# A two-layer diffusion trunk: the second layer's experts in blocks of 64 rows, with unsplit fp32 weights in two column groups

### What is the reference?

```python
def moe(h, router_w, router_bias, w1, w3, w2):          # h (256, 1024) in the second layer
    scores = sigmoid(h @ router_w)                        # 16 experts in 4 groups
    sel = scores + router_bias
    grp = argmax(sum of the two best sel of each group)
    idx = the two best sel of that group                  # top-2
    w_sel = scores[idx] / sum(scores[idx])
    y = 0
    for e in range(16):                                   # w1, w3 (1024, 512), w2 (512, 1024), all fp32
        he = silu(h @ w1[e]) * (h @ w3[e])
        y = y + gates[:, e:e + 1] * (he @ w2[e])
    return y
x = x + g2x * moe(modulate(rmsnorm(x, norm_g), sh2x, sc2x), ...)
return rmsnorm(x, final_g)
```

### What was edited?

The first layer's experts keep their code. The second layer's loop goes over 17 blocks of 64 rows: 16 experts and one further block for the first list that exceeds 64 rows; what is left after that goes to the overflow stage in blocks of 64. Weights are used as they land, as plain fp32, with 64 rows as the stationary operand: w1 and w3 write two column groups of one bank, and so do the two halves of w2's columns. Nine slots hold raw matrices: two are loaded from the output stage, three from the start of the norm stage, two at its end, one at the start of the expert stage and one after the logits.

```diff
+BLOCK, EXTRA = (P, P // 2), (0, 1)
...
+NARROW_AT = (RING + 2 * CH, upper(3), RING, RING + CH, upper(0), upper(1), upper(4), LO + 6 * D, upper(2))
+NARROWS = len(NARROW_AT)
+EARLY, MIDDLE, LATE = 2, 5, 7
+NBLK = NE + EXTRA[1]
+def narrow_place(kind, b):
+    if b == 0 and kind != "w2":
+        return KINDS.index(kind)
+    if b == NBLK - 1 and kind == "w2":
+        return 3 * NBLK - 1
+    return 3 * b + {"w1": -1, "w3": 0, "w2": 4}[kind]
+NARROW_MATRIX = {narrow_place(kind, b): (kind, b) for kind in KINDS for b in range(NBLK)}
+def narrow_slot(T, kind, m):
+    return T.f(NARROW_AT[m % NARROWS], DE // P, D) if kind == "w2" else T.f(NARROW_AT[m % NARROWS], KD, HALF)
...
+def load_narrow(T, sp, m, extra=None):
+    kind, b = NARROW_MATRIX[m]
+    sp.dma_start(narrow_slot(T, kind, m), expert_weights(T, 1, kind, b if b < NE else extra)).then_inc(T.narrow_landed[m % NARROWS], 16)
+def load_narrows(T, sp, first, end):
+    for m in range(first, end):
+        load_narrow(T, sp, m)
...
+class NarrowBuffers:
+    def __init__(self, T):
+        f, blk = T.f, BLOCK[1]
+        self.rows = f(LO, 2, D)[0:blk]
+        self.xT = f(LO + 2 * D, 2, KD, blk)
+        self.y = f(LO + 3 * D, 2, HALF)
+        self.hs = f(LO + 4 * D, 2, DE)
+        self.s = f(LO + 5 * D, DE // P, blk)
+        self.gT = f(LO + 5 * D + DE // P * blk, 2, DE // P, blk)
...
+class NarrowPrograms:
+    def gpsimd(self, pool):
+        T, S, B = self.T, self.S, self.B
+        for b in range(2, NBLK):
+            pool.wait_ge(S.rows_turned, b - 1)
+            if b == NE:
+                pool.wait_ge(S.lists_ready, 1)
+            gather_rows(T, S, pool, b, 1)
+    def sync(self, sp):
+        T, S = self.T, self.S
+        extra = None
+        for m in range(NARROWS, 3 * NBLK):
+            kind, b = NARROW_MATRIX[m]
+            kind_before, b_before = NARROW_MATRIX[m - NARROWS]
+            sp.wait_ge(S.down_done if kind_before == "w2" else S.up_done, b_before + 1)
+            if b == NE and extra is None:
+                sp.wait_ge(S.lists_ready, 1)
+                extra = sp.value_load(T.f(KEEP + K_OVEXP, 8).bitcast(I32)[0:1, 0:1], min_val=0, max_val=NE - 1)
+            load_narrow(T, sp, m, extra)
+    def tensor(self, pe):
+        T, S, B, ps, ident, blk, groups = self.T, self.S, self.B, self.T.ps, self.ident, self.blk, self.groups
+        def weights(kind, b):
+            m = narrow_place(kind, b)
+            pe.wait_ge(T.narrow_landed[m % NARROWS], 16 * (m // NARROWS + 1))
+            return narrow_slot(T, kind, m)
+        def turn_rows(b):
+            pe.wait_ge(S.rows_landed[b % 2], (NE // 2 + b // 2 + 1) * 16)
+            if b >= 1:
+                pe.wait_ge(S.xT_ready, b)
+            for k in range(KD):
+                ins = pe.transpose(ps[:, 2, k * blk:(k + 1) * blk], every(B.rows[:, b % 2, :], KD)[:, k, :], ident[0:blk, 0:blk])
+            ins.then_inc(S.rows_turned, 1)
...
+        def up(b, part):
+            if part == 0:
+                pe.wait_ge(S.xT_ready, b + 1)
+                if b >= 2:
+                    pe.wait_ge(S.hs_ready, b - 1)
+            w1, w3 = weights("w1", b), weights("w3", b)
+            for k in range(part * KD // 2, (part + 1) * KD // 2):
+                for cols, w in zip(groups, (w1, w3)):
+                    ins = pe.matmul(ps[cols, b % 2, :], B.xT[:, b % 2, k, :], w[:, k, :], start=(k == 0), stop=(k == KD - 1))
+            if part == 1:
+                ins.then_inc(S.up_done, 1)
+        def turn_hidden(b):
+            pe.wait_ge(S.hs_ready, b + 1)
+            if b >= 1:
+                pe.wait_ge(S.g_ready, b)
+            for k in range(DE // P):
+                ins = pe.transpose(ps[:, 3, k * P:(k + 1) * P], every(B.hs[:, b % 2, :], DE // P)[:, k, :], ident)
+            ins.then_inc(S.h_turned, 1)
+        def down(b):
+            pe.wait_ge(S.g_ready, b + 1)
+            if b >= 2:
+                pe.wait_ge(S.y_ready, b - 1)
+            w2 = weights("w2", b)
+            for k in range(DE // P):
+                for h, cols in enumerate(groups):
+                    ins = pe.matmul(ps[cols, 4 + b % 2, :], B.gT[:, b % 2, k, :], w2[:, k, h * HALF:(h + 1) * HALF],
+                                    start=(k == 0), stop=(k == DE // P - 1))
+            ins.then_inc(S.down_done, 1)
+        turn_rows(0)
+        for b in range(NBLK):
+            up(b, 0)
+            if b >= 1:
+                turn_hidden(b - 1)
+            up(b, 1)
+            if b + 1 < NBLK:
+                turn_rows(b + 1)
+            if b >= 1:
+                down(b - 1)
+        turn_hidden(NBLK - 1)
+        down(NBLK - 1)
...
+    def scalar(self, act):
+        T, S, B, ps, blk = self.T, self.S, self.B, self.T.ps, self.blk
+        def store(b):
+            act.wait_ge(S.y_ready, b + 1)
+            for h, part in enumerate(self.groups):
+                act.dma_start(T.y_dram[b * blk:(b + 1) * blk, h * HALF:(h + 1) * HALF], B.y[part, b % 2, :]).then_inc(S.y_stored[b % 2], 16)
+        for b in range(NBLK):
+            act.wait_ge(S.up_done, b + 1)
+            if b >= 2:
+                act.wait_ge(S.h_turned, b - 1)
+            act.activation(B.hs[:, b % 2, :], ps[:, b % 2, :], ACT.Copy).then_inc(S.hs_ready, 1)
+            act.wait_ge(S.h_turned, b + 1)
+            if b >= 1:
+                act.wait_ge(S.g_ready, b)
+            act.activation(B.s, ps[:, 3, :].rearrange("p (k h n) -> p k h n", h=2, n=blk)[:, :, 0, :], ACT.Silu).then_inc(S.act_done, 1)
+            if b >= 1:
+                store(b - 1)
+        store(NBLK - 1)
+        for half, stored in enumerate(S.y_stored):
+            act.wait_ge(stored, 32 * len(range(half, NBLK, 2)))
...
+            dve.tensor_copy(B.xT[:, b % 2].rearrange("p k n -> p (k n)"), ps[:, 2, :]).then_inc(S.xT_ready, 1)
...
+            dve.tensor_tensor(B.gT[:, b % 2], ps[:, 3, :].rearrange("p (k h n) -> p k h n", h=2, n=blk)[:, :, 1, :], B.s, ALU.mult).then_inc(S.g_ready, 1)
...
+            dve.tensor_copy(B.y[:, b % 2, :], ps[:, 4 + b % 2, :]).then_inc(S.y_ready, 1)
...
+        turned(0)
+        turned(1)
+        for b in range(NBLK):
+            product(b)
+            if b + 2 < NBLK:
+                turned(b + 2)
+            copy_y(b)
+            if b < 3:
+                overflow_lists(T, dve, then, lists, b, S.lists_ready if b == 2 else None)
...
+        then(stt(b.ovf, bc(b.cnt, 2, (P, NE, nb)), float(P // blk), b.ovk[:, 0], ALU.mult, ALU.is_gt))
         then(red(b.nov_f, ovflat, AX.X, ALU.add))
+        if b.extra:
+            then(ts(b.nov_f, b.nov_f, float(b.extra), 0.0, ALU.subtract, ALU.max))
...
-def gather_rows(T, S, pool, e):
-    B, b = ExpertBuffers(T), RouteBuffers(T, NT)
-    pool.indirect_dma_start(B.rows[:, e % 2, :], None, T.h2_dram,
-                            bass.IndirectOffsetOnAxis(ap=b.rows_u[:, 0, e:e + 1], axis=0)).then_inc(S.rows_landed[e % 2], 16)
+def gather_rows(T, S, pool, e, i):
+    blk, rows_u = BLOCK[i], RouteBuffers(T, i).rows_u
+    idx = rows_u[0:blk, 0, e:e + 1] if e < NE else T.f(KEEP + K_OVIDX, 8).bitcast(U32)[0:blk, 0:1]
+    pool.indirect_dma_start(T.f(LO, 2, D)[0:blk, e % 2, :], None, T.h2_dram,
+                            bass.IndirectOffsetOnAxis(ap=idx, axis=0)).then_inc(S.rows_landed[e % 2], 16)
...
     def sync(self, sp):
+        if self.i == 1:
+            load_narrows(self.T, sp, LATE, LATE + 1)
         sp.wait_ge(self.logits, 1)
-        load_matrix(self.T, sp, self.i, 5)
+        if self.i == 0:
+            load_matrix(self.T, sp, 0, 5)
+        else:
+            load_narrows(self.T, sp, LATE + 1, NARROWS)
...
+        S = ExpertSems(T, ctx, i) if i == 0 else NarrowSems(T, ctx)
+        route, moe = RoutePrograms(T, ctx, i, nt, S), ExpertPrograms(T, i, nt, S) if i == 0 else NarrowPrograms(T, S)
...
+    B, blk, first = ExpertBuffers(T), BLOCK[i], EXTRA[i]
+    nov = 2 * nt * P // blk - 1 - first
...
             lambda: out_stage(T, 1, XT, ...
+                              lambda sp: load_narrows(T, sp, 0, EARLY)),
+            lambda: norm_stage(T, 1, 1, of_x, lambda sp: (route_loads(T, sp, 1, XT), load_narrows(T, sp, EARLY, MIDDLE)), True,
+                               load_last=lambda sp: load_narrows(T, sp, MIDDLE, LATE)),
```

More of the change, by code:

```diff
@@ L115, in __init__ @@
         self.raw_landed = [ctx.enter_context(nc.semaphore(f"raw_landed{s}")) for s in range(RAWS)]
+        self.narrow_landed = [ctx.enter_context(nc.semaphore(f"narrow_landed{s}")) for s in range(NARROWS)]
         self.half_landed = [ctx.enter_context(nc.semaphore(f"sum_half_landed{h}")) for h in range(2)]
@@ L240, in norm_stage @@
     tag = f"n{i}{which}"
-    X, hT = f(XR, NT, D), (T.r(HI, 2, KD, NT * P)[:, 0] if split else f(HI, KD, NT * P))
+    X, hT = f(XR, NT, D), (T.r(HI, 2, KD, NT * P)[:, 0] if split else f(HI, KD, (NT, XT)[i] * P))
     hT_low = T.r(HI, 2, KD, NT * P)[:, 1] if split else None
@@ L845, in _, with out_stage @@
                 keep(NJ - 1)
-def out_stage(T, i, ntiles, O, oT, work):
```

(137 more changed lines are left out.)

13 lines of the change are left out of this document (4 added, 9 removed).

### Where does the old version spend its time?

How to read it: one execution, slowest core, us unless ns; L and a number is a source line. 1 busy time by engine, 2 the same in 40 slices (tenths; PEclk the granted TensorE clock), 3 DMA queues, 4 the chain that set the end, 5 groups by cost and what they waited for, 6 DMA issues and landing times. The chain is left out here.

```text
span 1484.8 us, 14504 instructions
## 1 busy us (share of the span) xinstructions
PE 1212.3 (82%) x5497; PEld 894.4 (60%) x5497; DVE 896.9 (60%) x1129; ACT 694.1 (47%) x825; POOL 109.0 (7%) x83
## 2 busy tenths in 40 slices
PE   4999977996945899999970699769672899999990
PEld 2777753564435788888850387635332688888870
DVE  1532136443245898888844576455524698888872
ACT  3422234352032677777742233342202677777761
POOL 0000001110002011000002011000001010000001
PEclk9999987897965999999985699959895899999995
DMA  9654246220057899999916567620009689999933
GB/s 374 237 199 177 107 183 250 86 100 3 0 190 282 301 397 408 415 417 415 384 43 228 186 216 268 213 74 1 4 22 385 245 355 412 414 416 414 408 136 113
DMA packets 67134, 351.86 MB, mean 237 GB/s; under 512 B 9908, under 2 KB 14132, under 8 KB 50676
## 3 DMA queue, kind: packets, MB, share of 16 engines
q1 hardware_dynamic: 49830, 294.05, 50.6%
q0 software_dynamic: 10944, 39.87, 7.3%
q10 hardware_dynamic: 6290, 17.00, 2.9%
HBM read 326.19 MB, written 24.71 MB: 236 GB/s over the span
## 5 line engine op out<-in xcount | busy, mean ns | idle before, releaser
L1355 PE MATMUL ps<-upper_split,low_split 128*128 128x512 f32 x1536 | 378.4, 400 | 17.3 <-DVE low_split L1491 12.4
L1355 PEld LDWEIGHTS ps<-upper_split,low_split 128*128 128x128 f32 x1536 | 292.6, 193 | 81.1 <-DVE low_split L1491 14.5
L1481 DVE TENSOR_TENSOR upper_split<-upper,upper_split 128x2048 fp32r<-128x2048 f32 x96 | 215.1, 2286 | 17.7 <-ACT upper_split L1424 17.5
L1481 DVE TENSOR_TENSOR ring_split<-ring,upper_split 128x2048 fp32r<-128x2048 f32 x92 | 206.3, 2286 | 18.1 <-ACT upper_split L1424 18.0
L1424 ACT ACTIVATE upper_split<-upper 128x2048 fp32r<-128x2048 f32 x96 | 178.6, 1908 | 61.4 <-PE ps L1355 53.3
L1424 ACT ACTIVATE upper_split<-ring 128x2048 fp32r<-128x2048 f32 x92 | 171.2, 1908 | 64.1 <-PE ps L1355 64.1
L486 PE MATMUL ps<-upper_split 128*128 128x512 f32 x576 | 139.1, 400 | 6.3 <-DVE upper_split L592 3.3
L486 PEld LDWEIGHTS ps<-upper_split 128*128 128x128 f32 x576 | 109.0, 191 | 37.9 <-issue 10.8
L1150 POOL DMA_INDIRECT low<-h_rows,keep x32 | 58.1, 1814 | 783.1 <-PE ps L1384 424.1
L1769 PE MATMUL ps<-upper_split 128*128 128x512 f32 x432 | 103.0, 397 | 0.0
L1363 PE MATMUL ps<-ring_split,low_split 128*128 128x512 f32 x384 | 95.2, 390 | 3.3 <-DVE ring_split L1481 3.3
(11 more groups left out here) (260 smaller groups left out, 1448.8 us busy)
## 6 DMA issues: line engine op xcount, KB each, us to landing
ring<-moe_w SPq DMA_DIRECT2D x48, 2048.0 KB, 10.4
upper<-moe_w SPq DMA_DIRECT2D x48, 2048.0 KB, 10.8
ring<-w_mod SPq DMA_DIRECT2D x14, 2048.0 KB, 7.8
expert_rows<-low ACTq DMA_DIRECT2D x32, 512.0 KB, 10.2
ring<-w_mod POOLq DMA_DIRECT2D x16, 1024.0 KB, 6.3
ring<-gla_w_in SPq DMA_DIRECT2D x6, 2048.0 KB, 10.6
ring<-att_w_in SPq DMA_DIRECT2D x5, 2048.0 KB, 8.1
upper<-mod_rows SPq DMA_DIRECT2D x3, 1536.0 KB, 8.2
```

Of the source, the lines that this page charges most:

```text
L1355: ins = pe.matmul(ps[:, bank, :], tokens[:, part, k * P:(k + 1) * P], high[:, piece * HALF:(piece + 1) * HALF], start=(part == 0 and first ...
L1481: dve.tensor_tensor(low_slot(T, m)[:, at], raw_slot(T, m)[:, at], high_slot(T, m)[:, at].bitcast(F32), ALU.subtract).then_inc(S.w_low, 1)
```

### How fast was the old version?

| what | before |
|---|---|
| median time of 3 runs | 1488.34 us (1485.21 to 1489.39) |
| the profiled execution's own time / its span | 1486.74 us / 1484.8 us |
| busy share of the span: TensorE, VectorE, ScalarE | 82%, 60%, 47% |
| expert weight loads, both layers | 96 of 2048 KB, 10.4 to 10.8 us from issue to landing |
| in 1060 to 1485 us: weight loads / gathers / row stores | 48 of 2048 KB / 16 / 16 of 512 KB |
| TensorE's granted clock in 1200 to 1440 us | 1.00 of full speed |

### What did the forecast say?

TensorE's need falls to about 221 us, so DMA bounds the expert loop: 97 MB take 234 us from about 1170 us, the last store lands near 1412 us, 40 us earlier, giving 1448 us from 1488; range 1428 to 1486.

### Faster or slower?

Change in run time: -2.5%.

The changed kernel takes 1450.09 us (median of 4 runs, 1447.57 to 1453.71) against 1487.16 us of the kernel before beside it: a ratio of 0.9752, 95% interval 0.9737 to 0.9767. The forecast was 1448 us, 1428 to 1486.

The account below looks back on a forecast made before the run.

Parts of the forecast that it names:

- TensorE closes the stage, though transfers are full: Second layer's expert loop, kernel before: DMA full at about 415 GB/s but stopping by 1420 us, while TensorE works on.
- Products in two column groups overlap; a pair of 512 columns costs 0.95 us, a block 13 us: Expert loop on TensorE: 12 overlapping pairs take 11.4 us, with transposes about 13 us; 17 blocks need about 221 us.
- The remaining 97 MB take 234 us at 415 GB/s and start near 1170 us; the last weights land near 1404 us: Expert loop's transfers: bytes left after nine early matrices, started when the first up products are done, at 415 GB/s.
- The row stores queue behind three weight loads, 5 us: Norm stage before the loop: its row stores wait behind three weight loads, charged 5 us.
- The last store comes 8 us behind the last weights: End of the expert loop: last weights land near 1404 us, last store near 1412 us.
- More than one list over 64 places would cost 45 us a block: Overflow blocks run serially, about 45 us each; two further blocks give 1538 us; any slower outcome had chance 0.15.
- If the column pairs did not overlap, near 1560 us: Expert loop: without overlap TensorE needs 22 us a block, time near 1560 us; any slower outcome had chance 0.15.

### Why was the prediction right, and where its steps were off?

The forecast was 1448 us, the changed kernel takes 1450.1, where the kernel before takes 1487.2. The main cause of the 37 us: **TensorE, which closed the second layer's expert loop with 17.7 us of work per expert, has only 12.3 us per block, so that the weight transfers close it now: 3 x 2.1 MB and half a MB of rows per block are 17 us at 401 GB/s, and nine of the 51 matrices are there before the loop.** In the kernel before, with a third of TensorE's products left out and all else kept, the time fell by 25 us to 1461.9 us. In the changed kernel, with half the bytes of 42 of its 51 weight transfers left out, it fell by 47 us to 1403.1 us. The first says that TensorE was the old limit, the second that the bytes are the new one.

For the 12 us beyond 25, the traces show where they lie. With the products left out of the kernel before, the transfers fell off near 1409 us and the last row store was issued at 1426.0; in the changed kernel near 1406 and at 1415.4. So some 3 us are an earlier end of the transfers. Some 8 us are less work behind them: with the products left out, TensorE still waited twice there for VectorE's splitting, 6.0 us in all. What brought the 3 us was not taken apart. Both loops load 42 matrices after the first slot comes free (48 - 6 and 51 - 9), so three more slots paid for the 17th block; the gathered and stored rows are 16.8 MB before and 8.9 MB after, which I estimate at 20 us at 401 GB/s; but the changed loop moved its bytes at 401 where the lightened old one reached 427 GB/s, which over 97 MB I estimate at 15 us. Issuing the loads ahead of the loop as early as they stand brings little in sum: with all five early ones behind the row stores the changed kernel took 1452.6 us, not clear of its 1450.1.

- *TensorE closes the stage, though transfers are full.* Right. What told it in the profile before was that TensorE still worked without idle time for 21 us after the transfers had ended near 1421 us, and for 27 of the 30 us to its last product.
- *Products in two column groups overlap; a pair of 512 columns costs 0.95 us, a block 13 us.* The mechanism was right, the size somewhat high. Four pairs take 3.65 us, 0.91 us a pair, where eight full-width fp32 products of 512 columns, one after another, took 7.13 us in the kernel without the block in line, 0.89 us each; a block takes 12.3 us. The Trainium skill, page "TensorE: Matmul & The Clock Gate", section "Measured speedup vs the span model", has three products of 32 output columns in column groups at 2.38 times the speed of one after another; here two of 64 ran close to twice as fast.
- *The remaining 97 MB take 234 us at 415 GB/s and start near 1170 us; the last weights land near 1404 us.* The end was right by luck, by two errors that cancel. The first slot was free at 1164.1 us already, and the rate of the loop, by its windows from 1220 to 1380 us, was 401 GB/s: 97 MB then take 242 us. The transfers dropped off after 1404 us.
- *The row stores queue behind three weight loads, 5 us.* Half right. The stores took 14.1 us to land in place of 3.6, and the routing began 9.4 us later. But the first product came at 1155.3 us as before, because the first gather, issued as the weights ahead of it ran out, was there 6 us after its issue, where before it had taken 13, and because the turned rows are not split any more: from the turn to the first product it is 2.0 us, where it had been 4.4. So nothing was lost against the kernel before, while a gain was missed: with the stores put ahead of these loads the kernel took 1443.3 us.
- *The last store comes 8 us behind the last weights.* It came some 10 us behind. TensorE had its last wait for a transfer end at 1381.8 us and then worked for 32 us, the first 5 of them at half clock.
- *More than one list over 64 places would cost 45 us a block.* With the list that exceeds 64 places sent through the overflow stage and not the block in line, the kernel took 1491.3 us, and that block alone 56 us. The danger was under-priced by 11 us: serial stages pay their latencies, here 17.6 us from the issue of the loads to their first use, and a half clock at the start. Only one list exceeded 64 places, so it did not come about. Nothing in the profile before could show that.
- *If the column pairs did not overlap, near 1560 us.* Not shown. With the same products put one group behind the other the chip still overlapped the last four records of a run of eight with the first four of the next, and the kernel took 1465.1 us, with 15.9 us a block.

### What carries over to other kernels?

Where two limits lie within a few per cent, ask of each which one still works when the other has stopped; relieve it and the gain ends at the other, so price the second limit before the change. Loads ahead are worth their bytes where the transfers would idle (4.2 MB in the output stage: 9.3 us), and cost where a store on the critical path lands behind them (6.3 MB ahead of two row stores: 6.8 us). Capacity that is cut to the common case needs its exception in line: the one overflowing block cost 56 us alone and 15 us in the stream (with it, the loop's last product ended at 1413.6 us, without it at 1398.7).

### What did the runs show of the hardware?

- Two fp32 products of 64 output columns each, issued by turns into two column groups, start together and run at the speed of one: records 0.43 us apart for both. Issued in runs of four products per group, four of eight records still overlap with the next run, and a block takes 15.9 us in place of 12.3.
- The clock fell in waits for transfers. TensorE was idle for 4.65 us ahead of 1381.83 us and then ran records 0.86 us apart, twice the usual step, up to 1387 us:

```profile
1381.83 1.09 PE L1150 MATMUL ps<-upper,low 128*64 128x512 f32 x1 [4.65 <-DMA ring<-moe_w]
...
1382.71 1.06 PE L1150 MATMUL ps<-upper,low 128*64 128x512 f32 x1
...
1390.62 0.59 PE L1150 MATMUL ps<-upper,low 128*64 128x512 f32 x1
1391.05 0.59 PE L1150 MATMUL ps<-upper,low 128*64 128x512 f32 x1
```

  That is 1.2 in place of 2.4 GHz. A loop held by transfers so has a slower TensorE as well (0.91 granted on the mean); after the idle 0.93 us ahead of 1409.90 us it stayed at full clock.
- The transfers' rate at full share was not one number: 427 GB/s in the old loop with a lightened TensorE (1220 to 1400 us), 391 to 405 in the windows of the new one. Why is not shown. The Trainium skill, page "DMA: Bandwidth & Descriptors", section "Where 436 GB/s comes from", puts the ceiling at 435 GB/s. The changed kernel's highest window, 432 GB/s in 1392 to 1396 us, lies just below it; in the changed kernel with no load ahead of the row stores 1130 to 1140 us read 441 GB/s at a DMA share of 1.03, so short windows are good to some per cent only. The same section has about 358 GB/s as what binds transfers between HBM and SBUF, one core's half of what a memory stack gives two; the windows of this loop from 1180 us on, with the kernel on one core, are above that (379 to 432 GB/s).
